# Splitting the middle of each expert block into two halves, and its gate weights into three pieces

**Profile.** The page is one execution under the profiler, slowest core; times in us unless marked ns, Lnnn a source line. Parts: engine busy times, 40 slices in busy tenths (PEclk is TensorE's granted clock), DMA queues, the critical chain, the costliest instruction groups (busy, mean ns, idle before and its releaser), DMA issues.

```text
span 1668.0 us, 19236 instructions
## 1 busy us (share of the span) xinstructions
PE 1481.8 (89%) x6529; PEld 1081.2 (65%) x6530; DVE 926.6 (56%) x1050; ACT 732.7 (44%) x847; POOL 199.8 (12%) x249
## 2 busy tenths in 40 slices
PE   7899988788499999999999968979699999969968
PEld 6788754434377677777777744544388788858746
DVE  6833145413688888888888852462634224421543
ACT  4333222201388888888888841341123213321120
POOL 1011000013211111211111110130000000000030
PEclk8999867788599999999999988979799999979979
DMA  5122410023099999999999976200012222222201
GB/s 203 66 86 101 175 78 1 0 91 128 30 394 387 389 392 398 378 394 384 411 380 395 384 217 194 88 13 14 0 51 101 101 102 101 101 101 99 77 7 44
DMA packets 65683, 294.35 MB, mean 176 GB/s; under 512 B 17950, under 2 KB 20060, under 8 KB 53340
## 3 DMA queue, kind: packets, MB, share of 16 engines
q1 hardware_dynamic: 53100, 270.61, 42.5%
q10 hardware_dynamic: 7168, 14.59, 2.4%
q0 software_dynamic: 5360, 8.40, 1.6%
HBM read 289.91 MB, written 12.85 MB: 182 GB/s over the span
## 4 chain that ended last, share of the span: by engine, by line
PE 62%; DVE 17%; issue 10%; ACT 5%; DMA 2%; DVEq 2%; POOL 1%; SPq 0%; ACTq 0%; POOLq 0%
PE ps L794 11%; PE ps L815 10%; DVE ring_r L1741 8%; PE ps L457 7%; PE ps L619 5%; PE ps L569 3%; PE ps L768 3%; PE ps L847 3%; PE ps L653 3%; ACT hi L1284 2%; PE ps L412 2%; PE ps L646 2%; PE ps L501 2%; PE ps L675 2%; PE ps L536 2%
## 5 line engine op out<-in xcount | busy, mean ns | idle before, releaser
L1741 DVE TENSOR_TENSOR ring_r<-ring,hi 128x2048 fp32r<-128x2048 f32 x192 | 426.5, 2285 | 42.4 <-ACT hi L1284 42.4
L1284 ACT ACTIVATE hi<-ring 128x2048 fp32r<-128x2048 f32 x192 | 356.4, 1908 | 2.5 <-PE ps L600 2.5
L1465 DVE TENSOR_TENSOR ring_r<-ring,ring_r 128x4096 fp32r<-128x4096 f32 x25 | 110.6, 4425 | 174.0 <-ACT ring_r L1155 174.0
L815 PE MATMUL ps<-ring_r,ats 128*128 128x512 f32 x768 | 179.0, 396 | 4.0 <-DVE ats L1871 3.2
L815 PEld LDWEIGHTS ps<-ring_r,ats 128*128 128x128 f32 x768 | 147.2, 192 | 35.8 <-issue 4.8
L1155 ACT ACTIVATE ring_r<-ring 128x4096 fp32r<-128x4096 f32 x25 | 90.5, 3620 | 167.2 <-PE ps L815 133.7
L1014 POOL TENSOR_TENSOR rsv<-msv,half 128x1 f32<-128x1 f32 (+2 forms) x32 | 33.4, 1044 | 840.2 <-DVE msv L1425 840.2
L619 PE MATMUL ps<-ring_r,XTS 128*128 128x512 f32 x512 | 129.2, 395 | 1.8 <-DVE XTS L1746 1.8
L619 PE MATMUL ps<-hi,XTS 128*128 128x512 f32 x512 | 126.6, 389 | 0.0
L653 PE MATMUL ps<-hi,HIDS 128*64 128x512 f32 x512 | 126.4, 400 | 0.0
L794 PE MATMUL ps<-ring_r,ring_r 128*128 128x512 f32 x512 | 123.1, 393 | 1.8 <-DVE hi L1859 1.8
(11 more groups left out here) (295 smaller groups left out, 1903.6 us busy)
## 6 DMA issues: line engine op xcount, KB each, us to landing
ring<-in_w_gate SPq DMA_DIRECT2D x32, 2048.0 KB, 9.7
ring<-in_w_up SPq DMA_DIRECT2D x32, 2048.0 KB, 12.0
ring<-in_w_down SPq DMA_DIRECT2D x32, 2048.0 KB, 9.8
ring<-in_w_ff SPq DMA_DIRECT2D x16, 2048.0 KB, 8.3
ring<-in_w_in SPq DMA_DIRECT2D x8, 2048.0 KB, 8.4
X<-in_x ACTq DMA_DIRECT2D x8, 512.0 KB, 5.3
ring<-in_w_out SPq DMA_DIRECT2D x2, 2048.0 KB, 7.6
M<-results ACTq DMA_DIRECT2D x8, 512.0 KB, 7.3
```

The source lines that it names most:

```text
L815: ins = pe.matmul(ps[:, 2 * t + c, :], ATS[a][:, 4 * (n % 4) + k, t * P:(t + 1) * P], w[b][:, k, c * 512:(c + 1) * 512], start=(n % 4 == 0 ...
L1284: act.activation(HI[u][:, c], ring[:, s, c], ACT.Copy).then_inc(w_hi, 1)
L1465: vec.tensor_tensor(ring_r[s][:, :], ring[:, s, :], split_hi[j % 2][:, :].bitcast(F32), ALU.subtract).then_inc(s_lo, 1)
L1741: vec.tensor_tensor(ring_r[s][:, c], ring[:, s, c], HI[u][:, c].bitcast(F32), ALU.subtract).then_inc(w_lo, 1)
```

**Timings so far.**

- median time: 1669.06 us
- profiled execution: its time, its span: 1669.94 us, 1668.0 us
- granted TensorE clock, mean of the span: 0.915
- TensorE matmul busy: 1481.8 us, 89%
- VectorE busy: 926.6 us, 56%
- ScalarE busy: 732.7 us, 44%
- DMA bytes, mean rate over the span: 294.35 MB, 176 GB/s
- stage of the experts, first to last down product: 463.2 to about 985 us

**Task.**

```python
    def expert_block(args):
        xb, e = args
        hid = jax.nn.silu(xb @ w_gate[e]) * (xb @ w_up[e])
        return hid @ w_down[e]

    y_buf = lax.map(expert_block, (x_buf.reshape(NB, MOE_BLOCK, D), block_expert)).reshape(P, D)
    y = jnp.sum(y_buf[dest].reshape(T, TOP_K, D) * weights[..., None].astype(h.dtype), axis=1)
```

**Modification.** The gate weights are split in three pieces (a half and two quarters) in place of two, so seven pieces per expert are counted in place of six. ScalarE copies the second piece (a quarter) right after Silu, ahead of the copy of the hidden rows. The up sums, the product with Silu's result, the rounding copy and the first down pass run in two halves (two pairs of 128-column groups); the second half of the up sums goes to another PSUM bank, and the first down pass takes its products pair by pair. Ahead of the first expert, VectorE begins its weight remainders only after GpSimd has issued the first gather and a small memset behind it.

```diff
--- before.py
+++ after.py
@@ -88,6 +88,8 @@
 
 ITEMS = [(i, h, kind) for i in range(TT) for h in range(HEADS) for kind in "dm"]
 FIN_STEP = 13
+PARTS = [(0, 0, UNIT // 2), (0, UNIT // 2, 3 * UNIT // 4), (0, 3 * UNIT // 4, UNIT),
+         (1, 0, UNIT // 2), (1, UNIT // 2, UNIT), (2, 0, UNIT // 2), (2, UNIT // 2, UNIT)]
 BANKS = {"d": (2, 3, 6, 7), "m": (4, 5, 1, 0)}
 
 
@@ -166,6 +168,7 @@
         LAMP = m(13632, 2 * QK)[0:1]
         IOS, ROWV = m(10112, BLK).bitcast(I32), m(10176, 2 * TT)
         POS1H, BLK1H, BLKV = m(10240, 2 * TT, BLK), m(10752, 2 * TT, BLOCKS_HELD), m(11264, 2 * TT, BLOCKS_HELD)
+        ASKED = m(15488, 1)[0:1]
         ROWF, HALF2 = m(15360, BLOCKS_HELD)[0:BLK], m(15424, BLOCKS_HELD)[0:BLK]
         QKM = X[:, :, :].rearrange("p t d -> p (t d)").rearrange("p (c t) -> p c t", c=8)
         HN = m(4096, TT, D)
@@ -260,6 +263,7 @@
         idx_kept = [sem(f"idx_kept{k}") for k in range(2)]
         waits_met = sem("waits_met")
         ids_ready = sem("ids_ready")
+        rows_asked = sem("rows_asked")
         rows_in = sem("rows_in")
         xt_full = sem("xt_full")
         xt_hi = sem("xt_hi")
@@ -613,7 +617,7 @@
 
                 def product(u, part):
 
-                    until(pe, w_lo if part else w_hi, e * 6 + (2 * u + 2))
+                    until(pe, w_lo if part else w_hi, e * 7 + (2 * u + 3))
                     w = (ring_r[raw[u]] if part else HI[u])[:, :].rearrange("p (k c) -> p k c", k=DT)
                     for k in range(DT):
                         ins = pe.matmul(ps[:, u, :], XTS[:, k, :, :].rearrange("p s b -> p (s b)"), w[:, k, :],
@@ -624,8 +628,11 @@
 
                     until(pe, gu_out, g * 2 + (u + 1))
                     for f in range(FT):
-                        ins = pe.matmul(ps[:, 2 + u, f * BLK:(f + 1) * BLK], GUS[:, u, f * P:(f + 1) * P],
+                        bank = 7 if u == 1 and f >= 2 else 2 + u
+                        ins = pe.matmul(ps[:, bank, f * BLK:(f + 1) * BLK], GUS[:, u, f * P:(f + 1) * P],
                                         SUM2[:, 0:BLK], start=True, stop=True)
+                        if u == 1 and f == 1:
+                            ins.then_inc(sum_full, 1)
                     ins.then_inc(sum_full, 1)
 
                 until(pe, xt_lo, g + 1)
@@ -637,14 +644,15 @@
                 summed(1)
                 turn_rows(g + 1)
                 until(pe, y_left, g * 2 + 1)
-                until(pe, w_lo, e * 6 + 6)
-                until(pe, hid_hi, g + 1)
+                until(pe, w_lo, e * 7 + 7)
                 w_rest = ring_r[raw[2]][:, :].rearrange("p (k c) -> p k c", k=FT)
                 w_top = HI[2][:, :].rearrange("p (k c) -> p k c", k=FT)
-                for c in range(2):
-                    for f in range(FT):
-                        ins = pe.matmul(ps[0:BLK, 4 + c, :], HIDS[:, 0, f, :], w_rest[:, f, c * 512:(c + 1) * 512],
-                                        start=(f == 0), stop=False)
+                for pair in range(2):
+                    until(pe, hid_hi, g * 2 + (pair + 1))
+                    for c in range(2):
+                        for f in (2 * pair, 2 * pair + 1):
+                            ins = pe.matmul(ps[0:BLK, 4 + c, :], HIDS[:, 0, f, :], w_rest[:, f, c * 512:(c + 1) * 512],
+                                            start=(f == 0), stop=False)
                 ins.then_inc(down_raw_used, 1)
                 until(pe, hid_ready, g + 1)
                 for c in range(2):
@@ -1090,6 +1098,7 @@
 
             pool.wait_ge(idx_kept[0], 1)
             gather_rows()
+            pool.memset(ASKED, 0.0).then_inc(rows_asked, 1)
             pool.wait_ge(ids_ready, 1)
             pool.wait_ge(xt_full, 1)
             pick(0, 1)
@@ -1274,13 +1283,12 @@
             act.activation(P2, DM, ACT.Exp).then_inc(r_act, 1)
 
 
-            def weights_hi(e, u, half_, odd):
-
-
-                s = expert_slots(odd)[u]
-                if half_ == 0:
+            def weights_hi(e, part, odd):
+
+                u, a, b = PARTS[part]
+                s, c = expert_slots(odd)[u], slice(a, b)
+                if a == 0:
                     act.wait_ge(slot_in[s], raw_loads(e, odd, s))
-                c = slice(half_ * UNIT // 2, (half_ + 1) * UNIT // 2)
                 act.activation(HI[u][:, c], ring[:, s, c], ACT.Copy).then_inc(w_hi, 1)
 
             def rows_hi(g):
@@ -1295,33 +1303,35 @@
 
                 gate_or_up(0)
                 if ahead:
-                    weights_hi(e + 1, 0, 0, 1 - odd)
+                    weights_hi(e + 1, 0, 1 - odd)
                 gate_or_up(1)
-                act.wait_ge(sum_full, g * 2 + 1)
+                act.wait_ge(sum_full, g * 3 + 1)
                 act.activation(SG, ps[:, 2, 0:FT * BLK].rearrange("p (f b) -> p f b", f=FT),
                                ACT.Silu).then_inc(sg_ready, 1)
-                act.wait_ge(hid_gated, g + 1)
-                act.activation(HIDS[:, 0, :, :], HIDG, ACT.Copy).then_inc(hid_hi, 1)
+                if ahead:
+                    weights_hi(e + 1, 1, 1 - odd)
+                for pair in range(2):
+                    act.wait_ge(hid_gated, g * 2 + (pair + 1))
+                    f = slice(2 * pair, 2 * pair + 2)
+                    act.activation(HIDS[:, 0, f, :], HIDG[:, f, :], ACT.Copy).then_inc(hid_hi, 1)
                 rows_hi(g + 1)
                 if ahead:
-                    weights_hi(e + 1, 0, 1, 1 - odd)
-                    weights_hi(e + 1, 1, 0, 1 - odd)
-                    weights_hi(e + 1, 1, 1, 1 - odd)
+                    for part in range(2, 5):
+                        weights_hi(e + 1, part, 1 - odd)
                 act.wait_ge(y_out, g * 16 + 16)
                 for c in range(2):
                     act.wait_ge(y_full, g * 2 + (c + 1))
                     act.activation(YB[:, c, :], ps[0:BLK, 4 + c, :], ACT.Copy).then_inc(y_left, 1)
                 if ahead:
-                    for half_ in range(2):
-                        weights_hi(e + 1, 2, half_, 1 - odd)
+                    for part in range(5, 7):
+                        weights_hi(e + 1, part, 1 - odd)
 
             filled(act, "route")
             act.wait_ge(h_out, 16 * TT)
-            for u in range(3):
-                if u == 2:
+            for part in range(7):
+                if part == 5:
                     filled(act, "slots")
-                for half_ in range(2):
-                    weights_hi(0, u, half_, 0)
+                weights_hi(0, part, 0)
             act.wait_ge(tab_ready, 1)
             rows_hi(0)
             act.preload_act_table(ACT.Silu)
@@ -1734,10 +1744,10 @@
             vec.tensor_tensor(ids[:, :, 0], ROWF, HALF2, ALU.add).then_inc(ids_ready, 1)
 
 
-            def weights_lo(e, u, odd, half_):
-                s = expert_slots(odd)[u]
-                c = slice(half_ * UNIT // 2, (half_ + 1) * UNIT // 2)
-                vec.wait_ge(w_hi, e * 6 + (2 * u + half_ + 1))
+            def weights_lo(e, part, odd):
+                u, a, b = PARTS[part]
+                s, c = expert_slots(odd)[u], slice(a, b)
+                vec.wait_ge(w_hi, e * 7 + (part + 1))
                 vec.tensor_tensor(ring_r[s][:, c], ring[:, s, c], HI[u][:, c].bitcast(F32),
                                   ALU.subtract).then_inc(w_lo, 1)
 
@@ -1748,26 +1758,27 @@
 
             def block_vec(e, g, odd, last, ahead):
                 if ahead:
-                    weights_lo(e + 1, 0, 1 - odd, 0)
+                    weights_lo(e + 1, 0, 1 - odd)
                 vec.wait_ge(sg_ready, g + 1)
-                vec.wait_ge(sum_full, g * 2 + 2)
-                vec.tensor_tensor(HIDG, SG, ps[:, 3, 0:FT * BLK].rearrange("p (f b) -> p f b", f=FT),
-                                  ALU.mult).then_inc(hid_gated, 1)
-                vec.wait_ge(hid_hi, g + 1)
+                for pair in range(2):
+                    vec.wait_ge(sum_full, g * 3 + (pair + 2))
+                    f = slice(2 * pair, 2 * pair + 2)
+                    vec.tensor_tensor(HIDG[:, f, :], SG[:, f, :],
+                                      ps[:, (3, 7)[pair], 0:FT * BLK].rearrange("p (f b) -> p f b", f=FT)[:, f, :],
+                                      ALU.mult).then_inc(hid_gated, 1)
+                vec.wait_ge(hid_hi, g * 2 + 2)
                 vec.tensor_tensor(HIDS[:, 1, :, :], HIDG, HIDS[:, 0, :, :].bitcast(F32), ALU.subtract).then_inc(hid_ready, 1)
                 rows_lo(g + 1)
                 if ahead:
-                    weights_lo(e + 1, 0, 1 - odd, 1)
-                    for u in range(1, 3):
-                        for half_ in range(2):
-                            weights_lo(e + 1, u, 1 - odd, half_)
-
-            for half_ in range(2):
-                weights_lo(0, 0, 0, half_)
+                    for part in range(1, 7):
+                        weights_lo(e + 1, part, 1 - odd)
+
+            vec.wait_ge(rows_asked, 1)
+            for part in range(3):
+                weights_lo(0, part, 0)
```

(5 more changed lines are left out.)

**Forecast.** The prediction took VectorE's 16.40 us block with its 1.11 us gap as the bound, TensorE and DMA nearly full. The stage's gain, capped near 15 us by loads, plus the start's 3 us made 18 us: 1651 us, range 1640 to 1662.

**Effect.** New time over old: 0.9827, so faster.

The changed kernel takes 1641.34 us (median of four runs, 1640.13 to 1641.77) against 1668.76 us for the kernel before in the same rounds: 27.4 us less, ratio 0.9827 with a 95% interval of 0.9802 to 0.9853 (the two medians alone give 0.9836).

What follows compares the result with a forecast made beforehand.

Steps and rivals of the forecast that it cites:

- What bounded the block: Stage of the experts: VectorE repeats every 16.40 us with a 1.11 us gap the change removes; TensorE and DMA nearly full.
- What the engines gain: Stage of the experts: engines could run a block in about 15.8 us, 0.6 us less, 19 us over 32 blocks.
- The clock: TensorE in the stage: starting the down pass sooner may remove some clock drops (0.90 in one window); no time given.
- The loads as a cap: Stage loads: DMA share 1.00 at 399 GB/s; about 6 us idle DMA and the loads' lead cap the gain near 15 us.
- The lead: Gate loads in the stage: they land some 9 us ahead of use; beyond idle DMA only this lead can be used up.
- The start: Ahead of the first expert: with VectorE held back the gather's issue ends nearly 4 us sooner, the first product about 3 us.
- The rival: DMA already the true limit: blocks stay at 16.4 us, only the start's 3 us saved, 1666 us; within 0.5% given 0.17.

**Why the direction was right and the gain too small.**

The kernel got 27.4 us faster because VectorE no longer waits 1.11 us per expert block for ScalarE's copy of gate weights. ScalarE now copies a quarter while it would wait for the hidden rows, and VectorE's remainders start at once. With the gate weights in three pieces alone, the middle undivided and no wait for the gather, the stage of the experts fell from 519.25 to 496.43 us, 22.8 of the 24.4 us that the whole change took from it.

- **What bounded the block.** The prediction said that VectorE repeats every 16.40 us and that the gap sets this, with TensorE and DMA nearly full. Right: with the middle in halves alone, gap kept, the blocks that hold no fall of the clock and don't follow one stayed at 16.34 to 16.48 us; with a sixth of the weight bytes left out, the kernel before took 1667.84 us, ratio 0.9992 (0.9982 to 1.0001), so loads did not hold it.
- **What the engines gain.** The prediction put a block at 15.8 us, 0.6 us less, or 19 us in the stage. This term was too small. VectorE and ScalarE need less than TensorE (15.32 and 14.79 busy us in 16.00, against 15.91), and TensorE without its wait repeats every 15.56 us, 0.84 us less. The pieces alone give 15.87, the halves the last 0.31. With the sixth of the bytes left out of both kernels, so that no load is waited for, the change takes the stage from 518.99 to 483.87 us, 35.1 us: 25.2 us from 30 distances that are 0.84 us shorter, and nearly all of the rest from the clock.
- **The clock.** The prediction said that some drops of TensorE's clock might go, and gave no time for it. Before, nine blocks took 17.97 to 17.99 us (0.90 of the clock in a window of 16.40 us around each), each with one of 15.87 to 15.89 behind it: 33.87 us in place of 32.80, or 9.6 us in all. In each of the nine the clock fell behind a TensorE wait of 0.87 to 0.92 us ahead of the down pass, though not every such wait was followed by a fall. One of them in the kernel before, first the timeline, then a window behind it (us, busy us of PE, PEld, DVE, ACT, POOL; PEclk, DMA share, GB/s), with the clock at 0.50, its level of 1.2 GHz of the two, 1.2 and 2.4:

```profile
...
512.36 3.49 PE L646 MATMUL ps<-ring_r,HIDS 128*64 128x512 f32 x8 [0.90 <-ACT HIDS L1304]
...
```
```profile
...
512.90:515.60 2.70, 2.70 (x7) 1.34 (x6) 1.59 (x2) 2.70 (x2) 0.99 (x2) 0.50 0.99 425
...
```

  With the pieces alone, where that wait is 0.41 us, the 25 distances after the opening one are at 15.86 to 15.89 us, with no fall among them (1.00 from 471 to 868 us); in the changed kernel 18 distances after the opening one hold none. With the halves alone the wait is still 0.73 to 0.77 us, and the clock fell in eight blocks.
- **The loads as a cap.** The prediction read the DMA share of 1.00 at 399 GB/s as nearly full and left 6 us of idle DMA and 9 us of lead: 15 us at most in the stage. This is the step that failed. The mechanism was right: with a sixth of the weight bytes left out the changed kernel keeps 15.56 us to the end and takes 1632.57 us, its stage is 11.0 us shorter, and ScalarE's waits for loads are gone. The cap was mis-sized: the stage gave 24.4 us, close to the 35.1 us of the engines and the clock less the 11.0 that the loads took back. Both the cap of 15 us and the engines' 19 us had to be too small for that. The row of the kernel before and that of the changed one, over the same amount of loads (us, busy us of PE, PEld, DVE, ACT, POOL; PEclk, DMA share, GB/s):

```profile
...
470.00:950.00 480.00, 458.39 (x2298) 343.50 (x2298) 424.68 (x259) 405.97 (x373) 91.11 (x116) 0.97 0.99 391
...
```
```profile
...
470.00:930.00 460.00, 452.50 (x2324) 342.27 (x2323) 432.89 (x320) 418.36 (x436) 110.98 (x117) 0.99 1.01 408
...
```

  480 us at 391 GB/s and 460 us at 408 GB/s are the same 188 MB: 20 us, not 6, lay between a share of 0.99 and the rate at which the loads do limit (407 GB/s from 750 to 930 us, where ScalarE waits for them). A share of 1.00 at 399 GB/s did not show that limit. The Trainium skill's page "HBM Reference", section "Specifications (TRN2)", says that a core streaming alone measures about 425 GB/s, bounded by its DMA engines. The 408 GB/s here, with small gathers among the loads, come near it.
- **The lead.** It was used up as forecast: a gate load's landing went from 9.7 to 16.3 us after its issue, and the first waits for loads came about 750 us into the span, after some 20 blocks. The stage is 24.4 us shorter and the loads' own time 20, so some 4 us are left for the lead, an estimate, where the prediction had 9.
- **The start.** The prediction saved about 3 us by letting the first gather be issued before VectorE begins. Right in the trace: from the gather's issue to the first product 6.92 us, against 10.28 before and 10.54 with VectorE's wait taken out again. The times can't separate the latter from the changed kernel (1643.37 us, ratio 0.9834, interval 0.9817 to 0.985).
- **The rival.** That DMA was already the true limit and the blocks would stay at 16.4 us did not come about: they fell to 15.56 us, and DMA limited only from about the twentieth on.

What stays open: why a fall of the clock followed nine of the 21 waits of 0.87 to 0.95 us in the kernel before and not the others, and why the stretches outside the change differ by up to 5.4 us ahead of it and 4.3 us behind it between kernels. The latter nearly cancel between the kernels before and after (+2.05 and -3.02 us).

**What to carry to other kernels.**

When two engines hand pieces to each other in a fixed order, look for the place where one waits while the other is about to need its output, and cut the piece so that it fits that wait. Its place counted more than its size: three pieces with the quarter copied later, behind the hidden rows and the turned rows, took 1664.26 us, the same pieces with the quarter copied in the wait 1649.33, and the kernel before, run beside each, 1669.45 and 1669.71. A DMA share near 1.00 doesn't size the room that is left: compare the rate with the highest one seen in the trace, watch the time to landing (9.7 us before, 16.3 after), and price drops of the clock that the gap brings about along with the gap.

**What was not expected of the hardware.**

- The DMA share stood at 0.99 with 391 GB/s and at 1.01 with 408 GB/s: the share saturates before the rate does.
- The issue of the first gather on GpSimd took 4.85 to 4.92 us beside VectorE's remainders and 1.23 us with VectorE held back; in all six kernels without the hold it ended 1.11 us after VectorE's run. In the stage the same issue took 0.96 us before, and mostly 1.83 to 1.87 us in the changed kernel. That VectorE has no gap beside it any more is not the reason: with the three pieces alone the gap is closed too, and the issue takes 0.96 us. There it begins 0.10 us ahead of VectorE's remainders (720.26 and 720.36 us), in the changed kernel 0.22 us behind them (711.88 and 711.66 us). The longer issue cost the blocks nothing: with a sixth of the weight bytes left out it takes as long, and every block stays at 15.55 to 15.57 us. The Trainium skill's page "SBUF — State Buffer", section "SBUF: two separate sides", tells of a port pair that VectorE and GpSimd share: whichever of the two starts first, GpSimd or a VectorE instruction with two SBUF inputs against a GpSimd instruction that reads SBUF, holds it for its whole instruction, and the other blocks. The trace agrees with it at 4.85 against 1.23 us, and at 1.83 against 0.96 us by which began first. At the start the issue outlasts VectorE's whole run of two or three instructions, while in the stage it ends within the run; what makes that difference is not shown.
